# Layer 0's modulation: four chunks before the first projection, eight inside the gated attention's levels, each as eight wide products

**Trace summary.** How to read it: one execution, slowest core, us unless ns; L and a number is a source line. 1 busy time by engine, 2 the same in 40 slices (tenths; PEclk the granted TensorE clock), 3 DMA queues, 4 the chain that set the end, 5 groups by cost and what they waited for, 6 DMA issues and landing times.

```text
span 2182.0 us, 25173 instructions
## 1 busy us (share of the span) xinstructions
PE 1795.5 (82%) x9192; PEld 918.8 (42%) x9192; DVE 502.6 (23%) x1132; ACT 434.6 (20%) x841; POOL 184.6 (8%) x310
## 2 busy tenths in 40 slices
PE   1899997979978899797978389967878878789783
PEld 1544474664533344343434255545533333334331
DVE  1100155542531111010101610255421000011004
ACT  2120123353111111111111330235211111111111
POOL 0000000000011111111111000000011111111110
PEclk7999997989899999899989699979889999999997
DMA  8921210841549989999996712200659999999973
GB/s 291 363 97 39 77 39 1 307 157 43 228 153 416 413 356 417 417 381 418 392 416 256 292 40 77 77 1 0 251 216 416 413 412 406 400 402 380 413 291 135
DMA packets 142368, 561.86 MB, mean 257 GB/s; under 512 B 23578, under 2 KB 24292, under 8 KB 107108
## 3 DMA queue, kind: packets, MB, share of 16 engines
q1 hardware_dynamic: 119828, 520.08, 60.1%
q0 software_dynamic: 22464, 40.94, 5.0%
q10 hardware_dynamic: 16, 0.00, 0.0%
HBM read 610.23 MB, written 41.94 MB: 299 GB/s over the span
## 4 chain that ended last, share of the span: by engine, by line
PE 58%; DMA 25%; DVE 7%; issue 4%; ACT 4%; SPq 3%; POOLq 0%; DVEq 0%; POOL 0%; ACTq 0%
DMA wreg<-in_w_exp_up 22%; PE bank L825 18%; PE bank L404 7%; PE bank L410 6%; PE bank L846 5%; PE bank L712 4%; PE bank L377 3%; PE bank L736 2%; SPq L955 2%; DVE areg L1758 1%; PE bank L813 1%; SPq L877 1%; PE bank L811 1%; PE bank L505 1%; PE bank L687 1%
## 5 line engine op out<-in xcount | busy, mean ns | idle before, releaser
L825 PE MATMUL bank<-wreg,hreg 128*64 128x512 f32 x1152 | 282.2, 646 | 71.5 <-DMA wreg<-in_w_exp_up 70.1
L825 PE MATMUL bank<-qkreg,hreg 128*64 128x512 f32 x576 | 272.3, 629 | 46.8 <-issue 46.8
L825 PE MATMUL bank<-vreg,hreg 128*64 128x512 f32 x576 | 272.7, 629 | 0.0
L825 PEld LDWEIGHTS bank<-wreg,hreg 128*64 128x64 f32 x1152 | 93.0, 149 | 257.6 <-issue 257.5
L1713 DVE TENSOR_TENSOR tmp<-tmp,bank 128x256 f32<-128x256 f32 x72 | 30.3, 422 | 668.3 <-ACT tmp L1252 668.3
L825 PEld LDWEIGHTS bank<-qkreg,hreg 128*64 128x64 f32 x576 | 81.6, 145 | 216.5 <-issue 216.2
L404 PE MATMUL bank<-hreg,wreg 128*128 128x512 f32 (+2 forms) x416 | 159.8, 544 | 0.0
L410 PE MATMUL bank<-wreg,hreg 128*128 128x512 f32 (+1 forms) x384 | 157.0, 569 | 2.7 <-ACT hreg L1035 2.7
L1252 ACT ACTIVATE tmp<-bank 128x256 f32<-128x256 f32 x72 | 27.6, 383 | 622.0 <-PE bank L825 622.0
L846 PE MATMUL bank<-wreg,tmp 128*64 128x512 f32 x576 | 131.5, 597 | 24.0 <-issue 22.8
L846 PE MATMUL bank<-qkreg,tmp 128*64 128x512 f32 x288 | 130.3, 595 | 24.5 <-issue 24.5
(11 more groups left out here) (257 smaller groups left out, 2098.5 us busy)
## 6 DMA issues: line engine op xcount, KB each, us to landing
wreg<-in_w_exp_gate SPq DMA_DIRECT2D x72, 1024.0 KB
wreg<-in_w_exp_up SPq DMA_DIRECT2D x72, 1024.0 KB
wreg<-in_w_exp_down SPq DMA_DIRECT2D x72, 1024.0 KB
wreg<-in_w_mod SPq DMA_DIRECT2D x18, 2048.0 KB, 8.7
qkreg<-in_w_exp_gate SPq DMA_DIRECT2D x36, 1024.0 KB
qkreg<-in_w_exp_up SPq DMA_DIRECT2D x36, 1024.0 KB
qkreg<-in_w_exp_down SPq DMA_DIRECT2D x36, 1024.0 KB
vreg<-in_w_exp_gate SPq DMA_DIRECT2D x36, 1024.0 KB
```

What stands on the lines that cost most here:

```text
L825: last = mm(bank[2 + h][i * SLOTS:(i + 1) * SLOTS, :].rearrange("p (a n) -> p a n", a=2), xT[:, k, i * SLOTS:(i + 1) * SLOTS], w[i][:, :, ...
```

**Starting point.**

- time, median of 3: 2185.25 us (2181.4 to 2185.46)
- profiled execution: its time, its span: 2183.86 us, 2182.0 us
- TensorE products, weight loads, busy: 1795.5 us (82%), 918.8 us (42%)
- VectorE, ScalarE, GpSimd busy: 502.6, 434.6, 184.6 us
- mean granted TensorE clock: 0.92
- share of the chain that ended last: TensorE 58%, DMA 25%, VectorE 7%
- DMA in the first and second fortieth of the span: 291 and 363 GB/s

**Reference program.**

```python
for layer in range(DEPTH):                       # 2
    mod_l = (silu(c) @ w_mod[layer] + b_mod[layer])          # w_mod[layer]: 1024 x 6144
    mod_c = silu(c_ctx) @ w_mod[layer] + b_mod[layer]
    sh1, sc1, gt1, sh2, sc2, gt2 = split(mod, 6)             # for both streams
    h = modulate(rms_norm(x, g_pre_mix), sh1, sc1)           # needs sh1 and sc1 alone
    m = token_mixers(h, ...)    # h @ w_in (3088 columns); retention, gated linear attention, differential attention
    x = x + gt1 * rms_norm(m, g_post_mix)
    h2 = modulate(rms_norm(x, g_pre_ffn), sh2, sc2)
    x = x + gt2 * rms_norm(moe_ffn(h2, ...), g_post_ffn)
```

**Change tried.** Layer 0's chunks 0 to 3 (first shift and scale) stay ahead of the projections. Chunks 4 to 11 are worked one in each of the gated attention's eight levels. In both layers a chunk is now eight products of 512 columns: slice k of the contraction goes to column group k mod 4, so that PSUM holds four partial sums in 32 rows each, over all 512 columns. These are copied whole, and the product that turns them into columns, now eight small ones per chunk with a constant 0/1 matrix `pick`, also adds the four partial sums. The copy out of PSUM moves from VectorE to ScalarE, except for chunks 0 to 3. The 16 first loads are split: nine (inputs, first tables, gains, biases) behind chunk 1, seven behind the first slice of `w_in`, the late tables behind its second slice. The set-up computed from the seven moves behind the first normalisation. The gains of the later rows are formed after the levels, and the broadcasts wait for them (`gained`).

```diff
-        modb = [tmp[:, 3072 + i * P:3072 + (i + 1) * P] for i in range(2)]
+
+        def modb(n, i):
+
+            return (qkreg if (n, i) in BOOT_MODS else wreg)[:, 4096 + i % 2 * 512:4608 + i % 2 * 512]
...
-        BOOT_LOADS, LATE_LOADS = 16, 11
+        BOOT_MODS = [(0, i) for i in range(4)]
+        LATER_MODS = [(0, i) for i in range(4, 12)] + [(n, i) for n in range(1, DEPTH) for i in range(12)]
+
+        def turned_before(eng, n, i):
+
+            order = BOOT_MODS if (n, i) in BOOT_MODS else LATER_MODS
+            at = order.index((n, i))
+            if at >= 2:
+                product(eng, ("modt",) + order[at - 2])
+
+        EARLY_LOADS, BOOT_LOADS, LATE_LOADS = 9, 7, 11
...
-            return [("mod", n, i) for n in ([0] if l == 0 else []) for i in range(12)] + \
+            return [("mod", n, i) for n, i in (BOOT_MODS if l == 0 else [])] + \
                 [("in", l, i) for i in range(len(IN_LOADS))] + \
-                [("mod", n, i) for n in range(l + 1, min(l + 2, DEPTH)) for i in range(12)] + \
+                [("mod", n, i) for n, i in (LATER_MODS if l == 0 else [])] + \
                 [("out", l, 0), ("out", l, 1), ("sh", l, 0)]
...
                 def mod_rows(at, n, i):
 
 
-                    b = bank_of(pe, ("modp", n, i), "g" if n == 0 else "m")
-                    w = loaded(pe, at, ("mod", n, i))[:, 0:4096].rearrange("p (k n c) -> p k c n", k=KO, c=KO)
+                    b = bank_of(pe, ("modp", n, i), "g" if (n, i) in BOOT_MODS else "m")
+                    w = loaded(pe, at, ("mod", n, i))[:, 0:4096].rearrange("p (k n) -> p k n", k=KO)
                     for k in range(KO):
-                        for g in range(4):
-                            last = mm(b[32 * g:32 * g + 32, 0:P].rearrange("p (a n) -> p a n", a=2), cnd[:, k, :],
-                                      w[:, k, 2 * g:2 * g + 2, :], start=(k == 0), stop=(k == KO - 1))
+                        g = k % 4
+                        last = mm(b[32 * g:32 * g + 32, :], cnd[:, k, :], w[:, k, :], start=(k < 4), stop=(k >= 4))
                     done(last, ("modp", n, i))
 
                 def mod_turned(n, i):
 
                     taken(pe, ("modp", n, i))
-                    b = bank_of(pe, ("modt", n, i))
+                    b = bank_of(pe, ("modt", n, i), "l" if n == 0 and (n, i) not in BOOT_MODS else "g")
                     r = slice(i % 2 * 64, i % 2 * 64 + 64)
-                    pick = ident.rearrange("p (g r) -> p g r", r=32)[:, :, 0:2]
-                    for a in range(2):
-                        last = mm(b[r, a * 8:(a + 1) * 8].rearrange("p (g s) -> p g s", s=2), modb[i % 2][:, a * 64:(a + 1) * 64],
-                                  pick, start=True, stop=True)
+                    for c in range(KO):
+                        last = mm(b[r, 2 * c:2 * c + 2], modb(n, i)[:, c * 64:(c + 1) * 64], const("pick"), start=True, stop=True)
                     done(last, ("modt", n, i))
 
                 if l == 0:
-                    for i in range(12):
+                    for i in range(len(BOOT_MODS)):
                         mod_rows(0, 0, i)
                         if i == 0:
-                            boot(pe)
+                            early(pe)
                         else:
                             mod_turned(0, i - 1)
-                    mod_turned(0, 11)
+                    mod_turned(0, len(BOOT_MODS) - 1)
...
                         decays(v + 1)
                     else:
                         decays_across()
+                    if l == 0:
+                        mod_rows(0, *LATER_MODS[v])
+                        if v:
+                            mod_turned(*LATER_MODS[v - 1])
                     pe.wait_ge(sem(f"gla_qk{l}"), v + 1)
...
+                pe.wait_ge(sem(f"gained{l}"), 1)
...
+            def early_loads():
+                name = "early_loaded"
+                load(Xt[:, 0:2, :], x[0].rearrange("(t p) d -> p t d", p=P), name)
+                load(cst[:, 0:EARLY_WIDTH], consts[:, 0:EARLY_WIDTH], name)
+                load(Xt[:, 2:4, :], ctx[0].rearrange("(t p) d -> p t d", p=P), name)
+                for i, g in enumerate((g_pre_mix, g_post_mix, g_pre_ffn, g_post_ffn)):
+                    load(vec[:, :, i, :], g.rearrange("l (p k) -> p l k", k=KO), name)
+                for l in range(DEPTH):
+                    load(vec[:, l, 4:10, :], b_mod[l].rearrange("(j p k) -> p j k", j=6, k=KO), name)
...
+                name = "boot_loaded"
                 for l in range(DEPTH):
-                    load(vec[:, l, 4:10, :], b_mod[l].rearrange("(j p k) -> p j k", j=6, k=KO))
-                    load(diffg[:, l * 128:(l + 1) * 128], diff_norm_g[l].partition_broadcast(P))
-                    load(tmp[:, l * 256:(l + 1) * 256], diff_lambda[l].rearrange("a b -> (a b)").partition_broadcast(P))
-                    load(retl[:, l * 8:(l + 1) * 8], ret_decay_logit[l].rearrange("a b -> (a b)").partition_broadcast(P))
-                load(hreg[:, 0:len(LEVELS) * P], level_masks)
+                    load(diffg[:, l * 128:(l + 1) * 128], diff_norm_g[l].partition_broadcast(P), name)
+                    load(lamp[:, l * 256:(l + 1) * 256], diff_lambda[l].rearrange("a b -> (a b)").partition_broadcast(P), name)
+                    load(retl[:, l * 8:(l + 1) * 8], ret_decay_logit[l].rearrange("a b -> (a b)").partition_broadcast(P), name)
+                load(mskf, level_masks, name)
...
                     if l and m == 1:
                         rows_back(l - 1)
-                    if l == 0 and m == 3:
+                    if l == 0 and m == 1:
+                        early_loads()
+                    if l == 0 and item == ("in", 0, 0):
                         boot_loads()
-                    if l == 0 and item == ("in", 0, 0):
+                    if l == 0 and item == ("in", 0, 1):
...
+                def mod_copy(n, i):
+
+                    key = ("modp", n, i)
+                    b = product(act, key)
+                    turned_before(act, n, i)
+                    copy(modb(n, i).rearrange("p (c n) -> p n c", c=KO), b[:, :].rearrange("p (n c) -> p n c", c=KO), key)
...
                     for t in range(TILES):
                         enter_tile(0, t)
+                    boot_exps()
...
+                    if l == 0 and n:
+                        mod_copy(*LATER_MODS[n - 1])
...
+                    if l + 1 < DEPTH and 1 <= u <= 12:
+                        mod_copy(l + 1, u - 1)
...
                     normalised(0, 0)
                     normalised(0, 1)
-                    for i in range(12):
+                    for i in range(len(BOOT_MODS)):
                         mod_copy(0, i)
                         if i:
                             mod_column(0, i - 1)
-                    mod_column(0, 11)
-                    mod_gains(0)
+                    mod_column(0, len(BOOT_MODS) - 1)
+                    taken(dve, ("modt", 0, 0))
+                    taken(dve, ("modt", 0, 1))
+                    mod_gains(0, (SC1,), "modded")
                     normalised(0, 2)
                     normalised(0, 3)
-
-                if l == 0:
+                    boot(dve)
+                    V.tensor_copy(mskt[:, :], mskf)
...
+                    if l == 0 and v:
+                        mod_column(*LATER_MODS[v - 1])
+                if l == 0:
+                    mod_column(*LATER_MODS[NL - 1])
+                    taken(dve, ("modt", 0, 2 * SH2))
+                    taken(dve, ("modt", 0, 2 * SH2 + 1))
+                    mod_gains(0, (GT1, SC2, GT2), "gained")
...
```

More of the change, by code:

```diff
@@ L104, in shape_constants @@
     tk = np.arange(TILES * TOPK)[None, :]
+    c["pick"] = (t % 32 == np.arange(2)[None, :]).astype(f)
     c["pair1"] = (TOPK * (tk // TOPK * P + i[:, None]) + tk % TOPK + 1).astype(f)
@@ L116 @@
 CONSTS, MASKS = shape_constants()
-EARLY = ("ident", "ones", "row", "pair1")
+EARLY = ("ident", "ones", "row", "pair1", "pick")
 CONSTS = {k: CONSTS[k] for k in list(EARLY) + [k for k in CONSTS if k not in EARLY]}
@@ L176, in hybrid_block @@
         rsc = hreg[:, 3072:4096]
+        lamp, prod4, mskf = vreg[:, 4096:4608], vreg[:, 4608:4864], vreg[:, 4864:4864 + len(LEVELS) * P]
         small = tmp[:, 3448:4096]
@@ L291, in wait, with early @@
                     self.eng.wait_ge(self.s, self.n)
-        BOOT_LOADS, LATE_LOADS = 16, 11
+        BOOT_MODS = [(0, i) for i in range(4)]
[6 more added lines that the diff above has]
+        EARLY_LOADS, BOOT_LOADS, LATE_LOADS = 9, 7, 11
+        def early(eng):
+            eng.wait_ge(sem("early_loaded"), 16 * EARLY_LOADS)
         def boot(eng):
@@ L316, in placed @@
             for m, item in enumerate(static_loads(l)):
-                s = item[2] % NSLOT if item[:2] == ("mod", 0) else m % 2
+                s = item[2] if item[0] == "mod" and item[1:] in BOOT_MODS else m % 2
                 out_.append((item, s, held.get(s)))
@@ L322, in loaded @@
         def loaded(eng, l, item):
```

(110 more changed lines are left out.)

**After the run.** Run time went down by 1.7%.

The kernel after takes 2146.92 us, median of four (2141.3 to 2148.64), against 2184.98 us before: ratio 0.9825, 95% interval 0.9803 to 0.9847, 38 us faster. That is 1.75%: clear of the noise, but less than 2%. The forecast was 2139 us.

What follows compares the result with a forecast made beforehand. Loads bound the kernel until 103.23 us, then TensorE's products. Start -55, levels +23 and differential attention -14 sum to -46 us, from 2185 to a forecast of 2139 us, range 2114 to 2164.

Steps and rivals of the forecast that it cites:

- The start is 55 us earlier: First projection: waiting on fewer loads, its first product comes at 48 us instead of 103.23, 55 us less.
- A level costs 2.9 us more: Gated attention's eight levels: a chunk in each adds 1.9 us of products and 1.0 us of turning, 23 us over eight.
- an overlap of 3.6 between four column groups: A chunk's products in the levels: 16 records of 0.43 us each, divided by 3.6, give 1.9 us.
- The way to end slower: Levels and differential attention: column groups do not overlap on long products, a chunk takes 6.9 us, total 2236 us; slower 0.03.
- an overlap of only two: Chunk products in levels and differential attention: column groups overlap only twofold, total about 2163 us.
- The differential attention gains 14 us: Layer 1's twelve chunks: 3.91 + 0.40 us each become 2.9, 17 us in all, counted as 14 for their loads.
- The chances: Whole kernel: faster 0.95, same 0.02, slower 0.03.

**Why the prediction was right, and which of its terms were not.**

- **The main cause of the 38 us is that fewer bytes and less set-up stand ahead of the first projection.** Its first product starts at 47.43 us instead of 103.23. Of these 55.8 us the gated attention's levels, which now hold eight chunks, give back 23.1. By kernels that had one part each: the new order of the first loads and of the set-up behind them, with the old products and all twelve chunks in front, took 2173.5 us, 12 us under the kernel before. Eight chunks moved into the levels on top, products still old, took 2159.5 us, 14 us less. The wide products on top of both gave 2146.9 us, 12.6 us less. The shares hang on the order: with the wide products and all twelve chunks in front it was 2167.7 us, so the wide form is worth 5.8 us there, and the move 20.8 us behind it.
- **"The start is 55 us earlier" was right in size, and in part by luck.** It was argued from the landing of the last small table, 40.07 us, and 9 us for the first slice of w_in. After the change the last table that is needed lands at 23.08 us, and the 24 us from there to the first product are work that the forecast had at nothing: 6 us of ScalarE's and VectorE's normalisation and the first copy out of PSUM, 14 us of TensorE's turnings and of the third and fourth chunk's products, 2.9 us of ScalarE's scaling of the turned inputs, which was the last wait. The arrival of the slice came close to it: with the old products at the new places, the first weight load of the projection ended its wait for the slice at 44.86 us. The reason also left out that the order of the first loads and of the set-up counts by itself: with all twelve chunks in front, the new order brought the first product from 103.2 to 89.1 us, 14 of the 55.8 us. In the kernel before, VectorE copied the first chunk out of PSUM only at 51.42 us, behind the wait for the last small table and a set-up shared with ScalarE; the next chunks waited for it, no weight slot came free, and from 50 to 65 us the queues moved 203 GB/s. With the small loads and the set-up behind the projection's weights it was 385 GB/s.
- **"A level costs 2.9 us more" was right, but one factor of it had no source.** The rows show 7.64 instead of 4.75 us; the estimate of 1.9 us for a chunk and 1.0 for the turning met 1.85 and 1.02 in the chain of waits. The levels and the retention behind them took 23.1 us more, as the 23 us forecast. The 1.9 us came from an overlap of 3.6 between four column groups. The row that it was read from, 128-column records at 37 ns against 107 alone, gives 2.9; with that a chunk would have been 2.4 us and the eight levels 27 us. The rows after show 3.7, so the match of this term is luck.
- **The way to end slower was real, but its condition did not hold.** It asked that column groups do not overlap on long products. With all eight products in one column group the kernel took 2253.2 us in its one run, the forecast for that case was 2236; the start, at 53.95 us, and the differential attention, 48 us longer than before and not 43, make up most of the difference. The sixteen records of a chunk took 7.05 us there and 1.92 in four groups. The forecast for an overlap of only two, 2163 us, is 4 us less than its own terms give. The Trainium skill, "TensorE: Matmul & The Clock Gate", section "Measured speedup vs the span model", has 2.38 times for three column tiles at 512 columns; this case's rows show 7.05 / 1.92 = 3.7 times for four, in f32.
- **"The differential attention gains 14 us" was the step that missed most: it gained 7.7.** Layer 1's twelve chunks sit in it; 1.4 us were expected from each, less 3 us in all for their loads. Where TensorE alone sets the pace the saving is 6.91 - 5.62 = 1.3 us. But the stretch from the first to the twelfth chunk fell only from 74.8 to 69.4 us. With the weights of ten of these chunks not loaded it was 63.5 us, and in the kernel before, with the same left out, 75.2: once TensorE was faster, the 2 MB loads through two slots took back 5.9 us, not 3. The rest of the miss is units in which TensorE does not set the pace. In some of them the wait ends with ScalarE, which now also copies the chunks at 1.05 us each; how much that costs in all is not shown.
- **Not in the sum: TensorE's slow first products.** Up to 23 us after the start TensorE works one chunk and otherwise waits. The sixteen records of the third and of the fourth chunk then take 3.57 us each in the chain, against 1.85 in the levels, and the first sixteen records of the projection take 9.66 us, against 7.11 before and 6.87 a little later; the projections as a whole took 2.5 us more. Half pace is what the lower level of the clock gives: with all twelve wide chunks in front, a chunk took 3.64 us where the granted clock was 0.50 (1.2 GHz) and 1.92 where it was 1.00 (2.4 GHz). In the kernel after, the granted clock of the stretch from 29 to 44 us reads 1.00 all the same, so here the lower level is read from the pace and not from the clock. The Trainium skill, "TensorE: Matmul & The Clock Gate", section "Part 1: The HAM clock gate", says that "the default state is throttled, and activity releases the throttle"; the spacing of the rows agrees. In this place the wide form costs time: with the old products in the same places the projection started at 44.89 us in the profiled execution, 2.5 us earlier. Four old chunks in front and wide ones elsewhere was not run.
- **The chances said more than the range.** They gave 0.95 to faster and 0.02 to the same. If faster means by 2%, the line is at 2141 us: the forecast of 2139 stood just under it, about half of its range of 2114 to 2164 above it, and the measured 2146.9 is above it too. For a gain of any size 0.95 was sound; for one of 2% it was too much.

**What to carry to other kernels.**

Before a stage is made cheaper, ask what the first heavy work really needs: here it needed two of six modulation rows, and neither the other four nor the set-up tables. A wait for small tables and a small computation ahead of a copy out of PSUM can hold weight slots, and with them the load queues: here TensorE waited 7.7 us, and the queues moved 203 GB/s from 50 to 65 us, against 385 with both moved back. Work moved under another stage is worth its old place less its new price, and where that stage is bound by TensorE, the price is the full length of the products, so their form counts there. A form that is cheaper in a busy stage can be dearer at the start: measure it in each place.

**What the runs showed of the hardware that was not expected.**

- f32 products of 32 output rows on four column groups run at the same time almost fully: sixteen records of 512 columns in 1.92 us, 7.05 in one group. The old form, 64 records of 128 columns on the same four groups, needed 3.91 us for the same products, 61 ns a record. It needed 3.93 us at a granted clock of 0.50 too (52 to 56 us of the kernel before), where the wide form doubles to 3.64 us.
- Behind the long wait at the start the records of the kernel after ran at half their later pace while the granted clock of the windows view showed 1.00 (29 to 44 us: 3.57 us for a chunk, later 1.85). With the old products at the same places the view showed 0.50 from 23.1 to 27 us. In such a stretch the spacing of the records is the better witness.
- Two 2 MB slots in turn gave six chunks of weights from 358.7 to 397.0 us in the differential attention, 6.4 us each: 333 GB/s at a DMA share of 0.93. With four slots at the start it was 385 to 388 GB/s.
